# Unit preparations spread one per turn, and all own-token projections moved behind the key and value projections

**Trace summary.** How to read it: one execution, slowest core, us unless ns; L and a number is a source line. 1 busy time by engine, 2 the same in 40 slices (tenths; PEclk the granted TensorE clock), 3 DMA queues, 4 the chain that set the end, 5 groups by cost and what they waited for, 6 DMA issues and landing times. The chain is left out here.

```text
span 936.5 us, 14047 instructions; the slowest of 8 cores (921.4 to 936.5 us)
## 1 busy us (share of the span) xinstructions
PE 789.8 (84%) x5346; PEld 691.0 (74%) x5346; DVE 493.9 (53%) x1028; ACT 373.2 (40%) x822; POOL 170.1 (18%) x172
## 2 busy tenths in 40 slices
PE   3899999998499999886889998797898048985597
PEld 3899988887388888775778886697797026865596
DVE  3545444335347665524368658267045137897681
ACT  4646432223234433355665112232334135764440
POOL 1000004522101110214120011000001103335320
PEclk9999999999799999998999999699789556999799
DMA  6533332332524452344471664967520789887251
GB/s 189 192 116 121 73 124 68 91 90 78 149 66 118 106 137 74 85 127 127 143 208 61 174 185 139 255 176 192 148 52 1 127 155 208 190 198 253 93 178 46
DMA packets 156582, 124.35 MB, mean 133 GB/s; under 512 B 16225, under 2 KB 132449, under 8 KB 156513
## 3 DMA queue, kind: packets, MB, share of 16 engines
q1 hardware_dynamic: 156514, 123.44, 49.0%
HBM read 87.24 MB, written 36.18 MB: 132 GB/s over the span
## 5 line engine op out<-in xcount | busy, mean ns | idle before, releaser
L58 PE MATMUL ap_ps<-ap_w_hi,h_hi 128*128 128x260 f32 (+1 forms) x400 | 133.7, 334 | 4.0 <-DVE ap_w_lo L407 2.5
L60 PE MATMUL ap_ps<-ap_w_hi,h_lo 128*128 128x260 f32 (+1 forms) x400 | 130.8, 327 | 0.0
L59 PE MATMUL ap_ps<-ap_w_lo,h_hi 128*128 128x260 f32 (+1 forms) x400 | 130.4, 326 | 0.0
L1132 DVE SCALAR_TENSOR_TENSOR cd_acc<-cd_ps,taps,cd_acc 128x512 f32<-128x512 f32 (+2 forms) x96 | 72.0, 750 | 101.0 <-ACT cd_acc L951 98.8
L58 PE MATMUL cd_ps<-h_hi,cd_kv_hi 128*128 128x512 f32 x256 | 105.6, 413 | 8.3 <-DVE cd_kv_lo L1121 8.3
L60 PE MATMUL cd_ps<-h_hi,cd_kv_lo 128*128 128x512 f32 x256 | 101.3, 396 | 0.0
L59 PE MATMUL cd_ps<-h_lo,cd_kv_hi 128*128 128x512 f32 x256 | 100.9, 394 | 0.0
L58 PEld LDWEIGHTS ap_ps<-ap_w_hi,h_hi 128*128 128x128 f32 x400 | 76.8, 192 | 10.7 <-DVE ap_w_lo L407 2.9
L60 PEld LDWEIGHTS ap_ps<-ap_w_hi,h_lo 128*128 128x128 f32 x400 | 76.6, 192 | 6.4
L59 PEld LDWEIGHTS ap_ps<-ap_w_lo,h_hi 128*128 128x128 f32 x400 | 76.8, 192 | 5.9
L1376 PE MATMUL cd_ps_own<-cd_own_f,w_stage 128*128 128x256 f32 x256 | 67.7, 418 | 5.1 <-DMA w_stage<-in_w_in 5.1
(11 more groups left out here) (243 smaller groups left out, 1744.9 us busy)
## 6 DMA issues: line engine op xcount, KB each, us to landing
w_stage<-in_w_in SPq DMA_DIRECT2D x48, 512.0 KB, 5.5
ap_x_ring<-in_x SPq DMA_DIRECT2D x16, 512.0 KB, 4.0
k_s<-ap_x_ring SPq DMA_DIRECT2D x32, 256.0 KB, 2.8
a_s<-cd_out_t SPq DMA_DIRECT2D x32, 256.0 KB, 3.2
at_kk<-k_s SPq DMA_DIRECT2D x32, 256.0 KB, 8.5
v_s<-ap_v_out SPq DMA_DIRECT2D x16, 256.0 KB, 2.2
cd_K_u<-a_s SPq DMA_DIRECT2D x16, 256.0 KB, 3.0
kt_s<-cd_KT_u SPq DMA_DIRECT2D x16, 256.0 KB, 4.1
```

Source lines behind the costliest of these rows:

```text
L58: nc.tensor.matmul(out, w_hi, x_hi, start=first, stop=False)
L59: nc.tensor.matmul(out, w_hi, x_lo, start=False, stop=False)
L60: return nc.tensor.matmul(out, w_lo, x_hi, start=False, stop=last)
L1132: nc.vector.scalar_tensor_tensor(part, bank(turn, back, start), taps[:, tap_tile(turn), TAPS - 1 - back:TAPS - back], part, ALU.mult, ALU. ...
```

**Timings so far.**

| stretch of the span, us | what runs | busy us of matrix / vector / scalar engine | granted clock |
|---|---|---|---|
| 256.0 to 366.0 | key turns, each with an own tile | 108.7 / 69.6 / 41.6 | 0.98 |
| 376.0 to 452.0 | last key turns, value turns with two units | 62.5 / 30.2 / 37.3 | 0.91 |
| 460.0 to 571.5 | value turns with units, then with gates | 106.4 / 72.1 / 46.8 | 1.00 |
| 571.5 to 602.0 | first levels | 20.8 / 20.1 / 7.6 | 0.67 |
| 602.0 to 646.0 | end of first levels, chunks 0 to 5 | 40.9 / 25.9 / 12.9 | 1.00 |
| 663.0 to 722.0 | second levels, chunks 8 to 15 | 52.2 / 20.2 / 23.2 | 0.85 |

**Computes.**

```python
def reference(x, norm_w, w_in, conv_w, a_log, dt_bias, ...):
    h = rms_norm(x, norm_w)
    qkv_a, z_a, a_in, b_in, q_b, k_b, v_b, z_b, gate_a, gate_b = split(h @ w_in)
    qkv_a = silu(causal_depthwise_conv(qkv_a, conv_w))          # 4 taps
    q_a, k_a, v_a = split(qkv_a)                                # 4 heads x 128
    q_a, k_a = l2norm(heads(q_a)), l2norm(heads(k_a))
    beta, g = sigmoid(b_in), -exp(a_log) * softplus(a_in + dt_bias)
    o_a = chunk_gated_delta_rule(q_a, k_a, v_a, g, beta)        # triangular solve in a chunk, scan over chunks
    y_a = (rms_norm(o_a, dn_norm_w) * silu(z_a)) @ w_out_a
    y_b = (rms_norm(diff_attention(q_b, k_b, v_b, lam)) * silu(z_b)) @ w_out_b
    return x + (sigmoid(gate_a) * y_a + sigmoid(gate_b) * y_b) @ w_out
```

**Modification.** The order of the work is new. Keys are projected by pairs of passes (all heads for passes 0 and 1, then for 2 and 3), with the last three columns of pass 1 kept for the taps of pass 2. Unit `j` is the `j`-th key turn: its decay is made four turns later and its transposed keys and products five turns later, one unit in each turn, from the keys that are still in SBUF. The four diagonal blocks of a unit are gathered by four DMAs instead of scalar copies. The own tiles leave the projection turns. All 28 (queries, z, and the gates, now as split products as well) run behind the value turns: five among the levels of each group, one behind the last product of each chunk, two behind the last chunk. The second group's substitution is moved ahead of the chunks.

```diff
-    KV, GATES = 2 * HEADS, 2 * D_MODEL // P
-    OWN_TILES = 3 * HEADS
+    KV_TURNS = 2 * HEADS * TG
+    QUERIES, Z_TILES, GATES = HEADS, 2 * HEADS, 2 * D_MODEL // P
+    OWN_TILES = QUERIES + Z_TILES + GATES
+    DECAY_LAG, KEY_LAG = 4, 5
+    order = [(i, 2 * half + g) for half in range(HALVES) for i in STREAMS for g in range(2)] + [(HEADS + i, g) for i in STREAMS for g in range(TG)]
+    LEVEL_TILES = 5
+    CHUNK_TILE = {t: LEVEL_TILES + t if t < EARLY else 2 * LEVEL_TILES + t for t in range(TT)}
-    SUBST_TURNS = {5: (0, 5), 6: (0, 6), 7: (0, 6), 8: (0, 3), 9: (0, 3), 10: (0, 3), 11: (0, 2), 12: (0, 2), 14: (1, 2), 15: (1, 3)}
+    SUBST_TURNS = {14: (0, 3), 15: (0, 3), 16: (0, 4), 17: (0, 4), 18: (0, 4), 19: (0, 4), 20: (0, 4), 21: (0, 4),
+                   24: (1, 3), 25: (1, 3), 26: (1, 3), 27: (1, 3), 28: (1, 3), 29: (1, 3), 30: (1, 3), 31: (1, 3)}
...
 # sync: blocks of a unit
+                for b in range(P // BLK):
+                    sp.dma_start(rows_in[quad(b), span(n, i), :], LT_u[quad(b), j % LT_RING, :, quad(b)]).then_inc(s_gath[j % LT_RING], 16)
...
 # scalar
+            def event(x):
+                if query(x):
+                    start_taps(query(x))
+                if query(x - Q_SILU):
+                    activate(query(x - Q_SILU))
+                if query(x - Q_TURN):
+                    square(query(x - Q_TURN))
+                if x >= QUERIES:
+                    row_out(x)
+                if W_RING <= x + W_RING < OWN_TILES:
+                    split_w(KV_TILES + x + W_RING)
...
+            for u in range(KV_TURNS):
+                turn = kv(u)
+                for p in kv_splits(u):
+                    split_w(p)
+                if 0 <= u - DECAY_LAG < UNITS:
+                    decay(u - DECAY_LAG)
+                if 0 <= u - KEY_LAG < UNITS:
+                    copy_keys(u - KEY_LAG)
+                start_taps(turn)
+                if normed(kv(u - LAG)):
+                    square(kv(u - LAG))
+                activate(turn)
...
 # vector
+            for u in range(KV_TURNS):
+                turn = kv(u)
+                if 0 <= u - KEY_LAG < UNITS:
+                    products(u - KEY_LAG)
+                if kv(u - LAG - 1):
+                    write_out(kv(u - LAG - 1))
+                add_taps(turn)
+                for p in kv_splits(u):
+                    split_w(p)
+                if normed(kv(u - LAG)):
+                    norm_scale(kv(u - LAG))
+                if u in IN_TURN:
+                    blocks_in(IN_TURN[u])
+                if u in SUBST_TURNS:
+                    some_steps(*SUBST_TURNS[u])
+                if u == OUT_TURN:
+                    blocks_out(0)
...
+            event(2)
+            some_steps(1, STEPS)
+            event(3)
+            blocks_out(1)
+            place(1)
...
             for t in range(EARLY):
                 residual(t)
-                some_steps(1, SHARE)
+                event(CHUNK_TILE[t] - 1)
                 state(t)
-                if t == OUT_CHUNK:
-                    some_steps(1, STEPS)
-                    blocks_out(1)
-                if t == PLACE_CHUNK:
-                    place(1)
...
 # tensor
-            def gate(g, part):
-                for c in range(part * KT // 2, (part + 1) * KT // 2):
-                    last = nc.tensor.matmul(ps_own[:, g % OWN_BANKS, 0:OWN], gate_raw(g)[:, c, :], own_f[:, c, :], start=c == 0, stop=c == KT - 1)
+            def own_tile(x):
+                for c in range(KT):
+                    last = split3(nc, out, hi[:, c, :], lo[:, c, :], h_hi[TG - 1][:, c, t], h_lo[TG - 1][:, c, t], c == 0, c == KT - 1)
...
             def levels(g):
+                x = first_tile(g)
+                own_tile(x)
                 for step in (level5_first, level5, level6_first, level6):
-                    for n in range(g * PER, (g + 1) * PER):
+                    for n in passes(g):
                         step(n)
-                    half()
+                    x += 1
+                    own_tile(x)
...
             def state(t):
...
                     if t < TT - 1:
                         nc.tensor.matmul(bankS(i), K[n % 2][:, i, q, :], vn[:, i], start=True, stop=True).then_inc(s_ps, 1)
+                own_tile(CHUNK_TILE[t])
```

More of the change, by code:

```diff
@@ L580, in phase_chan_delta @@
     turns = []
[L581 to L601, removed]
@@ L613, in phase_chan_delta @@
-    assert all(sum(n for g, n in SUBST_TURNS.values() if g == x) == want for x, want in ((0, STEPS), (1, STEPS - AT_ONCE - SHARE * (EARLY - 1))))
+    order = [(i, 2 * half + g) for half in range(HALVES) for i in STREAMS for g in range(2)] + [(HEADS + i, g) for i in STREAMS for g in range(TG)]
+    for u, (tile, g) in enumerate(order):
+        turn = Turn()
+        turn.at, turn.tile, turn.group, turn.lead, turn.width, turn.mine = u, tile, g, 0, NB, False
+        turn.key = tile < HEADS
+        turn.weight = g // 2 * HEADS + tile if turn.key else HEADS + tile
+        turn.first = g % 2 == 0 if turn.key else g == 0
+        turn.halo = turn.key and g == 2
+        turn.saves = turn.key and g == 1
+        turns.append(turn)
@@ new lines, in phase_chan_delta @@
+    for x in range(QUERIES):
+        turn = Turn()
+        turn.at, turn.tile, turn.group, turn.lead, turn.width, turn.mine = KV_TURNS + x, x, None, LEAD, OWN, True
+        turn.key, turn.weight, turn.halo, turn.saves = False, KV_TILES + x, False, False
+        turns.append(turn)
+    norm_no = lambda turn: turn.at if turn.key else KEY_TURNS + turn.tile
+    normed = lambda turn: turn is not None and (turn.key or turn.mine)
+    tap_tile = lambda turn: turn.tile if turn.mine else turn.tile + HEADS
@@ new lines, in phase_chan_delta @@
+    starts = {turn.weight: turn.at for turn in turns if not turn.mine and turn.first}
+    ends = {turn.weight: turn.at for turn in turns if not turn.mine}
+    unit = lambda j: (turns[j].group, turns[j].tile)
+    kv = lambda u: turns[u] if 0 <= u < KV_TURNS else None
+    query = lambda x: turns[KV_TURNS + x] if 0 <= x < QUERIES else None
+    last_of = lambda g: KV_TURNS - TG + g
+    LEVEL_TILES = 5
+    CHUNK_TILE = {t: LEVEL_TILES + t if t < EARLY else 2 * LEVEL_TILES + t for t in range(TT)}
@@ L650, in phase_chan_delta @@
[L650 to L652 removed]
+        K, KT_ = [], []
+        for n in range(2):
+            K.append(over(f"K{n}", [P, HEADS, Q, P]))
+            KT_.append(over(f"KT{n}", [P, HEADS, Q, P]))
         quarter = lambda ap, j: ap[:, j * GK // 4:(j + 1) * GK // 4, :].rearrange("p (h c) t -> p h c t", h=HEADS)
@@ L695, in phase_chan_delta, with weights, weights_free @@
         w_v = w_in.rearrange("(c p) n -> p c n", p=P)
[L696 to L700, removed]
+        late_hi, late_lo = (h[TG - 1][:, :, 0:P] for h in (h_hi, h_lo))
+        def weights(p):
+            slot = p % RING if p < KV_TILES else (p - KV_TILES) % W_RING
+            return (kv_hi[:, slot], kv_lo[:, slot]) if slot < RING else (late_hi, late_lo)
+        def weights_free(engine, p):
+            if p >= KV_TILES + W_RING:
+                engine.wait_ge(s_mm, KV_TURNS + p - KV_TILES - W_RING + 1)
+            elif p >= KV_TILES:
+                engine.wait_ge(s_mm, (ends[p - RING] if p < KV_TILES + RING else KV_TURNS - 1) + 1)
+            elif p >= RING:
+                engine.wait_ge(s_mm, ends[p - RING] + 1)
         stack = lambda ap, n=Q: ap[:, None, :].to_broadcast([P, n, P])
@@ L711, in phase_chan_delta @@
         level_bank = lambda n: 2 * (n % PER)
-        pair_of = lambda turn: range(PAIR * turn.value, PAIR * (turn.value + 1)) if turn and turn.value is not None and turn.value < UNIT_TURNS else ()
-        value_at = lambda w: value_turns[w].at
-        key_turn = lambda m: kv_units[m % HEADS * TG + m // HEADS]
+        passes = lambda g: range(g * PER, (g + 1) * PER)
+        kv_splits = lambda u: [p for p in range(2, KV_TILES + 1) if u == (starts[p] if p < KV_TILES else KV_TURNS) - 2]
         def bank(turn, back=0, start=0):
             at = turn.lead - back + start
[L720 to L726, removed]
+            if turn.mine:
+                return ps_own[:, turn.tile % OWN_BANKS, at:at + turn.width - start]
+            return ps[:, turn.at % BANKS * NB + at:turn.at % BANKS * NB + at + turn.width - start]
         @block.sync
@@ L793, in _ @@
             sp.sem_clear(k.spent)
+            assert list(CHAN_FIRST) == tile_col[:len(CHAN_FIRST)]
             loaded = len(CHAN_FIRST)
-            for p, col in enumerate(CHAN_FIRST):
-                assert col == raw_col[p]
-            for u in range(len(turns) + LAG + 1):
-                while loaded < len(tiles) and tiles[loaded].at <= u + KV_AHEAD + 3:
+            for u in range(KV_TURNS):
+                while loaded < KV_TILES + 3 and (starts[loaded] if loaded < KV_TILES else KV_TURNS) <= u + 6:
@@ L799, in _ @@
                     load_w(loaded)
                     loaded += 1
```

(138 more changed lines are left out.)

670 lines of the change are left out of this document (273 added, 397 removed).

**Outcome.** Faster: a run takes 4.3% less time than it did.

The changed kernel takes 901.23 us, median of 4 runs (895.54 to 951.17). The ratio to the kernel before is 0.957, 95% interval 0.950 to 0.965: 4.3% faster, some 40 us. The ratio leaves out executions in which the cores of one die run longer at a lower granted clock than the others, such as the one of 951.17 us. The profiled execution took 902.34 us; its slowest core has a span of 900.6 us, against 936.5 us. A second set on another chip gave 899.62 us, ratio 0.954 (0.950 to 0.958).

A forecast was written before the change was run, and what follows sets the result against it. Bound by the matrix engine in the projections and a ring of small products, copies and additions in levels and chunks. Projections 76 us less, later stages 32 us more: 44 us less, 941.9 to 899; predicted 900 us, range 884 to 924.

The forecast's parts named there:

- 76 less 32: Whole kernel: projections 76 us shorter, later stages 32 us longer, so 44 us less, 941.9 to 899 us.
- the tail: Behind chunk 15: two late own tiles add 3 us.
- two units in a turn: Projections before: such a turn takes 12.35 us, about 6.4 over a plain one, engine idle 2 us; one unit costs 2.7.
- The allowance of 0.4 us a turn: Projections: 0.4 us a turn for taps, activation, two table loads, exponential and key copy, now in 16 turns instead of 8.
- the sum: Projections: five light turns 33 us, 16 turns at 8.9, 11 at 6.0, about 241 us instead of 317.
- The strongest counter-case: Vector engine late, turns 5 to 31 2 us longer, weight loads stall chunks: about 969 us; slower by over 2% 0.04.
- a chunk with an own tile: Chunks: 2.96 us without half a gate plus a 2.85 us own tile makes 5.8 us.
- the ring of products, copies and additions: Levels and chunks: small products, copies and additions in a ring bound the kernel there; no size given.
- Chunks 8 to 15: Second half of the chunks, now with own tiles: 22 us longer.
- Chunks 0 to 7: First half of the chunks: 46 us instead of 44, as 8 us of block transposes and copies go ahead.
- The first levels: Before chunk 0: five tiles (14 us) for two gates (7 us), paid by idle time and low clock: 0 change.
- Second levels: Levels between chunks 7 and 8: 5 us longer.

**Why the prediction was right, and which of its terms were off.**

The forecast was 900 us (884 to 924) and faster; 901.23 us was measured. That the two are only 1 us apart is luck, since errors offset each other: the projections gained 81 us instead of 76, the later stages paid 41 us instead of 32, and the parts ahead of and behind these stages, which the forecast put at nothing, grew by 4 us. The forecast's own terms, 76 less 32, also lead to 898 us and not to the 899 that it wrote.

**The main cause.** 60 us of own work left the 32 projection turns and cost only 41 us behind them, and the preparations of the 16 units cost 21 us less; a rest of about 4 us ahead of and behind these stages stands against it. These are stage times of the traces of four cores. No run put the own tiles back into the projection turns alone, so their part rests on the traces.

- Own work in the projections of the kernel before: twelve own tiles cost 36 us (107.2 us for twelve own tiles with a key turn each, against 5.93 us a plain key turn), seven gates 24 us (9.36 us turns against 5.93; the forecast had 25).
- Units: 65.3 us before, 43.9 us after, both over plain turns of 5.93 us.
- 36 + 24 + 21 = 81 us, as in the traces: 317.1 - 235.8 = 81 us.
- The later stages grew by 5.1 + 4.0 + 6.2 + 21.0 + 4.3 = 40.6 us. In matrix work they got 28 split tiles of 2.85 us for nine plain gates of 3.43 us, 80 - 31 = 49 us, of which some 8 us, by difference, found the engine waiting or at the low clock. The clearest place is the tail behind chunk 15: the engine was busy there for 4.7 of 8.0 us before, and three tiles (8.6 us) made it 4.3 us longer.

**Why the units got cheaper.** The forecast held that two units in a turn leave the matrix engine idle for about 2 us, and that one per turn would cost 2.7 us each. The size was right (43.9 / 16 = 2.7 us), the reason was incomplete. The idle time in the steady turns was 1.5 us on average (7.7 us in five waits), and 13 of the 21 us were a fault of the kernel before that the forecast did not name: in its first three turns with units the matrix engine waited 12.2 us for masked gates that GpSimd made behind the norms of late keys. With only the order of that list mended, the kernel before has projections of 303.3 us instead of 317.1. The other 8 us fit the steady waits of the matrix engine on the products of the vector engine (10.1 us in six waits once that list is mended). Those products waited behind the taps, and the taps behind 2.6 us of block copies on the scalar engine. The change moves the block copies to DMAs and the products ahead of the taps, one unit per turn comes on top, and no run separates these three.

One unit in each turn is not what makes the changed kernel fast. With two units in every second turn and everything in the same turn it took 921.95 us instead of 899.62 and waited 16.4 us on the exponential; with the two decays one turn ahead of the keys it took 894.41 us (on another chip), and its projections 230.3 us instead of 235.7. So in the changed order the lag between decay and keys keeps the exponential off the path. It does not explain the gain over the kernel before, which had decay and keys in one turn and shows no wait on the exponential. Why the pairs are then 5 us ahead of single units is not settled; they switch the activation table half as often, but the matrix engine shows only 1.7 us of waits that this could shorten.

**The projections, forecast 241 us, measured 235.8.** The allowance of 0.4 us a turn for the ring of taps, activation, table loads, exponential and key copy was too large: the sixteen turns that the sum counted at 8.9 us, 142 us, took 137.2 us, 8.6 each, and the matrix engine waited on that ring for 1.7 us in all. These 5 us are the whole miss; the five light turns took the 33 us and the last eleven the 66 us of the sum. The strongest counter-case, a vector engine that is late by 2 us in each of 27 turns, did not come: of the eleven turns behind the units one took 6.8 us and the other ten 5.93. Nor did own weights stall every chunk by 1 us; the chunks repeat at 5.82 us.

**The chunks, a tile of the right size but not in every chunk.** The forecast had 5.8 us for a chunk with an own tile: 5.82 us was measured, in both halves. The tile is paid in full as the profile shows no idle time of the matrix engine to fill: it was busy for all 11.92 us from chunk 8 to chunk 12 before, and for all 23.32 us of the same chunks after. So these chunks are bound by the matrix engine itself more than by the ring of products, copies and additions that the forecast named. Chunks 8 to 15 paid 21.0 us (22 forecast), but unevenly: the last three steps, which also hold transposes and output products for the own tokens, grew by 1.9, 3.6 and 4.1 us. Eight of the transposes (0.9 us) stand one step later than before, and the last step has a wait of 0.9 us on the vector engine; the three together grew by 9.6 us for 8.6 us of tiles. Chunks 0 to 7 paid 4.0 us instead of 2, as the first took 8.2 to 8.7 us, with norms and outputs of the queries in its vector list.

**The first levels, forecast 0, measured +5.1 us: the largest miss.** The vector work was counted as some 36 us and taken to hide under the 41 us of the stage. Its size was right and the waits inside it were left out: the list of the vector engine set the end of the stage. It has 34.5 us of work in 47.7 us, waits 11.8 us for tap copies of the queries that stand behind the levels' copies on the scalar engine, and ends with 8.1 us of block transposes and copies directly ahead of the first residual. With these put behind chunks 5 and 6 again, chunk 0 begins 40.9 us after the last tap copy instead of 48.8, and the kernel takes 896.19 us against 899.62; in the timed runs this difference is within the intervals.

**Second levels +6.2 us (5 forecast) and the tail +4.3 us (3 forecast)** are near on the four cores; over all eight the second levels grew by 8.0 us. In the second levels the matrix engine waits 4.7 us in one piece, behind a split for which the scalar engine waited 5.6 us on the load of own weights, while the DMA engines are full (share 0.90 to 0.96).

**A part of the gain that the forecast's prices make larger.** It counted a plain gate at 3.6 us (seven for 25 us) and a split tile at 2.85 us; for sixteen gates that is 12 us. With plain products in the changed kernel the time is 904.35 us against 899.62: the cheaper product is worth about 5 us of the 40. A plain gate costs 3.43 us, so a chunk saves 0.58 us by the split one, and in the second levels the saving turns into a longer wait for weights.

**What to carry to other kernels.**

Where two steps of a preparation share a bank and a scalar function stands between them, look whether the second waits for that function in its turn; if so, put it a turn later than the first (here 26 us of projections), and how many preparations share a turn matters less. Ahead of any restructuring, look for the first few turns of a stage that are longer than the steady ones: their excess (13 us here) can be one engine's list in the wrong order, and one moved piece gets it back. A piece of matrix work put into a chain of dependent steps was hidden only where the engine waited in that place of its list: in chunks without idle time it cost its full 2.85 us, in the tail, where the engine had been busy for 4.7 of 8.0 us, 8.6 us of it cost 4.3 us. Before vector work is taken to hide under a stage, count the waits inside its list too: 34.5 us of it filled 47.7 us.

**What was not expected of the hardware.**

- The clock can drop after a short wait. With two units in every second turn, the matrix engine ran at a granted clock of 1.00 up to a wait of 2.11 us on the exponential. From 358.44 to 361.8 us, in transposes and products without a pause, the granted clock was 0.50, the 1.2 GHz level, and products of 512 columns stood 0.43 us from start to start (361.04 less 360.61); from 361.87 us it was 1.00 again, the 2.4 GHz level, and they stood at 0.23 us (362.10 less 361.87). The Trainium skill, page "TensorE: Matmul & The Clock Gate", Part 1, gives 1.2 GHz as the cold and 2.4 GHz as the warm state; the trace agrees.
- A GpSimd instruction can hold up a vector instruction for its whole length. A step of the substitution took 1.02 us where the step of the same size ahead of it took 0.25, and ended when a mask product of GpSimd did. Timelines of the vector engine and of GpSimd in the changed kernel:

```profile
386.55 0.25 DVE L1175 TENSOR_TENSOR cd_term<-cd_A,cd_T 128x84 f32<-128x84 f32 x1
386.83 1.02 DVE L1177 TENSOR_TENSOR cd_T<-cd_T,cd_term 128x84 f32<-128x84 f32 x1
```
```profile
386.72 1.04 POOL L874 TENSOR_TENSOR cd_Lg_u<-gt,tok_g 128x512 f32<-128x512 f32 x1
```

  The Trainium skill, page "SBUF — State Buffer", section "Who interferes with whom", says that a vector instruction with two SBUF inputs contends with a GpSimd instruction that reads SBUF, and that the order of issue decides who blocks. Here GpSimd started 0.11 us earlier and the vector step ended at 387.85 us, 0.09 us after it: the trace agrees. It costs some 0.7 to 1.2 us in the unit turns looked at (three, between 385 and 404 us).
